# Forgetting attention's bias: from matmuls on TensorE to masked rows added by VectorE, head outputs copied by ScalarE

## Chip, core and metric

One core of one Trainium2 chip runs the whole program. The metric is device time of one execution in microseconds; lower is better. The core's compute engines are TensorE (PE in the profile, with its weight loads as PEld), VectorE (DVE), ScalarE (ACT) and GpSimd (POOL); SyncE (SP) issues most of the transfers. Each engine works through its own queue in order and waits on semaphores for the others. All matrix products of the large blocks are made of three passes over numbers split in two parts: `high` (rounded) and `rest` (what the rounding left).

## What is computed

Two blocks of a network over 256 tokens of width 1024: first a retention block with a feed-forward layer, then a block with a feed-forward layer, a mixer of two branches, a memory attention and another feed-forward layer. The change lies in the second branch of the mixer, the forgetting attention of 8 heads of width 128:

```python
def fox_attention(q, k, v, f_logit):
    scale = 1.0 / math.sqrt(dh)
    c = jnp.cumsum(jax.nn.log_sigmoid(f_logit), axis=1).transpose(0, 2, 1)
    def block(args):                                   # 128 queries
        s = jnp.einsum('bhqd,bkhd->bhqk', qi, k32) * scale
        s = s + ci[..., None] - c[:, :, None, :]       # the bias
        s = jnp.where(kpos[None, :] <= qpos[:, None], s, -jnp.inf)
        p = jax.nn.softmax(s, axis=-1)
        return jnp.einsum('bhqk,bkhd->bqhd', p, v32)
```

The term of the query, `ci`, is the same for a whole row of a softmax and drops out. So a head needs one bias row over the keys, the same for all queries, and the causal mask. The mixer's first branch is a gated recurrence (hgrn2); its normalised output, times a gate, goes through `w_branch_a`.

## The kernel before

**Staging.** The weights come as units of 128x2048 numbers (1 MB) through six slots. SyncE loads unit u when TensorE has used unit u-6; ScalarE makes `high` of it (L1377), VectorE `rest` (L1975), and TensorE multiplies (L829 to L831 in most blocks). In the projection block win2 (36 units, numbered u = 0 to 35 below) TensorE's loop (L1201) does the 24 matmuls of a unit and then small work that a table assigns to it: levels of the recurrence in units 8 to 25, and the heads of the forgetting attention from unit 26 on. `fox(n)` at unit 26+n does the scores of head n (for n < 8) and the output of head n-3. Units 34 and 35 hold outputs only; the last head's output comes inside brA. Tokens lie in two tiles of 128; the scores of a head are 128x384 in one PSUM bank, 128 keys for the first tile of queries, 256 for the second.

**A head.** TensorE first writes the bias: one matmul that spreads row n of `fbias` over all partitions (L1185), then one with an identity in bf16 that adds the causal mask to the two diagonal blocks (L1187), then the scores (L1190). VectorE takes the negative maximum of each tile (L2567), ScalarE the exponential with its sum (L1823). In the next unit VectorE scales the probabilities (`fox_scale`, L2097 to L2103) and transposes them in blocks into `fpT`; SyncE moves these through DRAM (L660 to L667), and the output's matmuls follow (L1198, L1199). VectorE copies the output out of PSUM into `fo` (L2649; head 7 at L2663).

**The order of an engine in unit u**, written out by hand. ScalarE: `high` of unit u+4, a projection's values or in units 29, 31, 33, 35 the tanh of a gate (L1782), in units 32 and 34 `at_high` (L1815), then the exponential of head u-26, and from there the next unit's `high`. VectorE: `fox_scale` of head u-27, `rest` of unit u+4, the maximum of head u-26, in the odd units the gate (L2611), other steps of the first branch's output (L2632 in units 26 and 28, L2640 in 27 and 29), in 32 and 34 `at_rest` (L2646), the copy of `fo`, in 28 and 30 a block transpose of the branch output (L2654).

**The first branch's output** is turned by GpSimd with 16 small transfers a tile (`turn_outputs`, L780; L415) from `oa_squares` to `hg`, split by ScalarE and VectorE into `at_high` and `at_rest`, and multiplied in brA. TensorE waits for both tiles of `at_rest` ahead of brA (L1236, `oa_rest`). The gate of unit 33 also waits for tile 1's 16 transfers, since it is written where `oa_squares` lay (L2608).

**The bias rows.** In unit 7 VectorE makes the running sum `fcum` (L2536 to L2543) and clears `fbias`; in unit 8 ScalarE copies it rounded (L1751) and VectorE adds the rest of the rounding in eight further rows (L2621). GpSimd's other work is the level differences of the recurrence (L743 to L759), up to unit 22 or so. `fcum` lies where `hi`, the recurrence's values, is written by ScalarE at unit 9 and 11 (L1774).

Of the kernel before, what the change touches and what calls it, by code (L numbers as in the profile page):

```python
# [38 lines left out]
P = 128  # L39
# [183 lines left out]
def build(nc, dram, out_dram):  # L223
    ctx = ExitStack()
    with ctx:
# [29 lines left out]
        for name, shape, dt in (  # L255
            ("ident", [P, P], F32), ("identb", [P, P], BF16), ("causal", [P, TT, P], BF16),
# [3 lines left out]
            ("meanvar", [P, TT, 2], F32), ("identr", [P, HH], F32R), ("eps", [P, 2 + 2 * TT], F32), ("negmax", [P, HH, 2], F32),  # L260
# [3 lines left out]
        identr = small["identr"]  # L264
        partsum = small["eps"][:, 2:2 + 2 * TT].rearrange("p (a t) -> p a t", a=2)
        ident, identb, causal = small["ident"], small["identb"], small["causal"]
# [96 lines left out]
        junk_h = place("junk_h", [P, TT, D], F32, area + 38 * KB)  # L363
# [3 lines left out]
        fbias = place("fbias", [P, P + S], F32R, area + 62 * KB)  # L367
# [34 lines left out]
        oa_turn = (sem("oa_blocked"), None, [sem(f"squares_landed{n}") for n in range(2)])  # L402
# [84 lines left out]
        eps_ready = sem("eps_ready")  # L487
        fox_blocked, fox_stored = sem("fox_blocked"), sem("fox_stored")
# [12 lines left out]
        CONSTS1, CONSTS2 = 8, 4  # L501
# [85 lines left out]
        def _(sync):  # L587
# [16 lines left out]
            def load(u):  # L604
# [16 lines left out]
                turn_probabilities(u)  # L621

# [17 lines left out]
            def turn_conv(u):  # L640
# [7 lines left out]
                else:  # L648
# [68 lines left out]
        def _(pool):  # L717
# [15 lines left out]
            pool.dma_start(identb[:, :], dram["c_identb"]).then_inc(consts2_landed, 16)  # L733
# [46 lines left out]
            def turn_outputs(tt):  # L780

                pool.wait_ge(oa_turn[0], tt + 1)
                move_squares(pool, hg[:, tt, :], oa_squares[:, tt, :], S, range(4), oa_turn[2][tt])
# [33 lines left out]
        def _(pe):  # L817
# [383 lines left out]
            for u in range(36):  # L1201
# [23 lines left out]
                for n in FOX_SLOT[u]:  # L1225
                    if n == 0:
# [3 lines left out]
                        pe.wait_ge(sem("fcum_rest"), 2)  # L1230
                        pe.wait_ge(consts1_landed, 16 * CONSTS1)
                        pe.wait_ge(consts2_landed, 16 * CONSTS2)
# [122 lines left out]
        def _(act):  # L1355
# [379 lines left out]
            for u in range(36):  # L1735
# [19 lines left out]
                if half:  # L1755
# [17 lines left out]
                    elif what == "i":  # L1773
                        scaled("win2", j, hi_[:, :, c])  # L1774
# [41 lines left out]
                for n in FOX_SLOT[u]:  # L1816
                    if n < HH:
# [135 lines left out]
        def _(vec):  # L1953
# [4 lines left out]
            def step(ins):  # L1958

                ins.then_inc(mine, 1)  # L1960
                steps[0] += 1
# [130 lines left out]
            def fox_scale(h):  # L2092
# [9 lines left out]
                vec.wait_ge(sem("fox_scaled"), TT * (h + 1))  # L2102
                vec.transpose(fpT[:, h % 3, :].rearrange("p (r m i) -> p r m i", r=4, m=3),  # L2103
# [848 lines left out]
```

## Time and profile before

| | before |
|---|---|
| median of 3 runs (lowest to highest) | 1052.01 us (1051.58 to 1052.37) |
| the profiled execution, time / span | 1051.45 / 1049.6 us |
| TensorE busy | 1042.6 us (99%), 4939 matmuls |
| its weight loads busy | 871.9 us (83%) |
| VectorE busy | 754.1 us (72%), 901 instructions |
| ScalarE busy | 599.0 us (57%), 800 instructions |
| GpSimd busy | 100.4 us (10%), 123 instructions |
| granted TensorE clock | 1.0 of full speed in all 40 slices |
| chain that ended last | PE 98%, DVE 1% |
| DMA | 239.70 MB, mean 228 GB/s |

The span is the time from the first to the last instruction of the profiled execution; the rest of its time lies around it. Busy time is the sum of an engine's instructions without overlaps. The ends of matmuls are modelled, so what a matmul holds TensorE for is read from the distance between starts. A timeline row gives start, duration, engine, line, operation, tiles, shape and count, and in brackets how long the engine was idle before it and who ended that.

### The profile page before, as it was taken

What the parts mean: (1) busy time and instruction counts of PE and PEld (TensorE: products, weight loads), DVE (VectorE), ACT (ScalarE), POOL (GpSimd) and SP (SyncE); (2) the same over time, 40 slices, a digit from 0 to 9 for tenths busy, and PEclk for the clock granted to TensorE, in tenths of its full rate; (3) what the DMA queues carried; (4) which work ended last, traced back from release to release, by engine and by line L of the source; (5) the groups of instructions that cost most, each with busy time, mean ns of one, the idle gap of its engine ahead of it and who ended that gap; (6) DMA issues with size and microseconds to landing.
All of it is one profiled execution on the core that took longest, in us unless ns stands there. A gap on an engine that the chain in (4) does not pass through costs nothing.

```text
span 1049.6 us, 13039 instructions
## 1 busy us (share of the span) xinstructions
PE 1042.6 (99%) x4939; PEld 871.9 (83%) x4939; DVE 754.1 (72%) x901; ACT 599.0 (57%) x800; POOL 100.4 (10%) x123
## 2 busy tenths in 40 slices
PE   9999999999999999999999999999999999999997
PEld 7888888888888888888888888888889988888886
DVE  5768778775787675468888978868788766767642
ACT  6473766765385655448784645555366657565531
POOL 1200000000000000000434501403110000000000
PEclk9999999999999999999999999999999999999999
DMA  9945899985587777558866755877675345777741
GB/s 359 396 140 175 288 296 302 296 272 191 181 280 234 244 235 231 198 182 278 250 186 226 241 161 174 255 248 280 223 264 196 119 165 202 245 233 242 242 160 40
DMA packets 97010, 239.70 MB, mean 228 GB/s; under 512 B 16517, under 2 KB 41269, under 8 KB 96821
## 3 DMA queue, kind: packets, MB, share of 16 engines
q1 hardware_dynamic: 91328, 225.22, 65.3%
q0 software_dynamic: 5184, 13.33, 3.6%
q8 instruction: 39, 0.64, 0.2%
q10 hardware_dynamic: 432, 0.33, 0.1%
q14 instruction: 27, 0.18, 0.0%
HBM read 216.29 MB, written 18.35 MB: 224 GB/s over the span
## 4 chain that ended last, share of the span: by engine, by line
PE 98%; DVE 1%; ACT 0%; issue 0%; DVEq 0%
PE ps L829 24%; PE ps L830 24%; PE ps L831 24%; PE ps L868 5%; PE ps L866 5%; PE ps L867 5%; PE ps L963 1%; PE ps L1153 1%; PE ps L1264 1%; PE ps L1263 1%; PE ps L1262 1%; PE ps L1014 1%; PE ps L1015 1%; PE ps L926 1%; PE ps L925 1%; PE ps L924 1%
## 5 line engine op out<-in xcount | busy, mean ns | idle before, releaser
L1975 DVE TENSOR_TENSOR rest<-raw,high 128x2048 fp32r<-128x2048 f32 x129 | 296.3, 2312 | 76.8 <-ACT high L1377 76.1
L829 PE MATMUL ps<-high,xt_high 128*128 128x512 f32 x824 | 324.4, 394 | 0.2 <-DVE rest L1975 0.2
L830 PE MATMUL ps<-rest,xt_high 128*128 128x512 f32 x824 | 320.8, 389 | 0.0
L831 PE MATMUL ps<-high,xt_rest 128*128 128x512 f32 x824 | 320.8, 389 | 0.0
L1377 ACT ACTIVATE high<-raw 128x2048 fp32r<-128x2048 f32 x129 | 244.6, 1911 | 76.2 <-DMA raw<-in_units_dram 76.0
L829 PEld LDWEIGHTS ps<-high,xt_high 128*128 128x128 f32 x824 | 154.8, 188 | 32.0 <-DVE rest L1975 0.6
L831 PEld LDWEIGHTS ps<-high,xt_rest 128*128 128x128 f32 x824 | 154.7, 188 | 32.2
L830 PEld LDWEIGHTS ps<-rest,xt_high 128*128 128x128 f32 x824 | 154.8, 188 | 30.9
L1980 DVE SCALAR_TENSOR_TENSOR rest<-raw,wgain,high 128x512 fp32r<-128x512 f32 x176 | 119.1, 748 | 35.4 <-ACT high L1381 35.4
L1381 ACT ACTIVATE high<-raw,wgain 128x512 fp32r<-128x512 f32 x176 | 110.9, 717 | 9.3 <-DMA raw<-in_units_dram 9.3
L1637 ACT ACTIVATE act<-ps,recips 128x256 f32<-128x256 f32 x44 | 18.4, 470 | 85.1 <-PE ps L831 85.0
L829 PE MATMUL ps<-high,ht_high 128*128 128x512 f32 x168 | 65.4, 389 | 0.0
L830 PE MATMUL ps<-rest,ht_high 128*128 128x512 f32 x168 | 65.4, 389 | 0.0
L831 PE MATMUL ps<-high,ht_rest 128*128 128x512 f32 x168 | 65.4, 389 | 0.0
L866 PE MATMUL ps<-high,xt_high 128*128 128x512 f32 x152 | 60.6, 398 | 0.0
L868 PE MATMUL ps<-high,xt_rest 128*128 128x512 f32 x152 | 59.4, 391 | 0.0
L867 PE MATMUL ps<-rest,xt_high 128*128 128x512 f32 x152 | 59.2, 389 | 0.0
L1397 ACT ACTIVATE xt_high<-ps 128x512 fp32r<-128x512 f32 x26 | 15.2, 598 | 58.4 <-PE ps L963 53.0
L2324 DVE SCALAR_TENSOR_TENSOR hid<-ps,recips,act 128x256 f32<-128x256 f32 x44 | 19.3, 479 | 39.7 <-ACT act L1637 39.6
L830 PEld LDWEIGHTS ps<-rest,ht_high 128*128 128x128 f32 x168 | 31.5, 188 | 6.6
L829 PEld LDWEIGHTS ps<-high,ht_high 128*128 128x128 f32 x168 | 31.5, 188 | 6.5
L831 PEld LDWEIGHTS ps<-high,ht_rest 128*128 128x128 f32 x168 | 31.5, 188 | 6.5
(375 smaller groups left out, 1473.2 us busy)
## 6 DMA issues: line engine op xcount, KB each, us to landing
raw<-in_units_dram SPq DMA_DIRECT2D x350, 512.0 KB, 4.7
gv_turned<-gv_blocked SPq DMA_DIRECT2D x11, 512.0 KB, 6.8
gv_t<-gv_turned SPq DMA_DIRECT2D x44, 128.0 KB, 3.3
turned<-blocked SPq DMA_DIRECT2D x22, 256.0 KB, 5.3
hid_t<-turned SPq DMA_DIRECT2D x88, 64.0 KB, 4.0
fox_turned<-fqT SPq DMA_DIRECT2D x6, 512.0 KB, 3.1
raw<-in_units_dram SPq DMA_DIRECT2D x8, 256.0 KB, 4.6
fqT<-fox_turned SPq DMA_DIRECT2D x16, 128.0 KB, 4.5
```

Source lines behind the costliest of these rows:

```text
L829: pe.matmul(out, sh, wh, start=first, stop=False)
L830: pe.matmul(out, sh, wr, start=False, stop=False)
L831: mm = pe.matmul(out, sr, wh, start=False, stop=last)
L866: pe.matmul(out, sh, wh, start=first, stop=False)
L867: pe.matmul(out, sh, wr, start=False, stop=False)
L868: mm = pe.matmul(out, sr, wh, start=False, stop=last)
L1377: act.activation(high[:, u % SLOTS, c], raw[:, u % SLOTS, c], ACT.Copy).then_inc(unit_high, 1)
L1381: ins = act.activation(high[:, u % SLOTS, c], raw[:, u % SLOTS, c], ACT.Copy, scale=g[:, k:k + 1])
L1637: act.activation(act_[:, j % 2, tt, :], gate_values[:, tt, :], ACT.Silu, scale=recips[:, c:c + 1])\
L1975: vec.tensor_tensor(rest[:, slot, c], raw[:, slot, c], high[:, slot, c].bitcast(F32), ALU.subtract).then_inc(unit_rest, 1)
L1980: ins = vec.scalar_tensor_tensor(rest[:, slot, c], raw[:, slot, c], g[:, q:q + 1], high[:, slot, c].bitcast(F32), ALU.mult, ALU.subtract)
L2324: ins = vec.scalar_tensor_tensor(hid[:, j % 2, :, tt, :], fold(values[:, tt, :]), recips[:, c + tt:c + tt + 1], fold(act_[:, j % 2, tt, :] ...
```

## The change

It does seven things. The two matmuls of bias and mask go, with their constants `identr` and `identb`, and the scores start their own sum. SyncE stores `fcum`'s eight rows in DRAM during the load of unit 13. GpSimd spreads each head's row over 128 partitions (`spread_bias`), at eight addresses, some free only after unit 25, after head 0's maximum or after head 3's scores, and adds the mask to the diagonal blocks (`mask_bias`). VectorE's maximum becomes `tensor_tensor_reduce`: -(score + bias), written back into PSUM, with its minimum as the negative maximum; it waits for the head's mask. ScalarE's exponential takes the sign back with scale -1. ScalarE takes over the copies of heads' outputs 0 to 6, behind the exponential, and VectorE's block transpose of head h waits for output h-3. The rounding of the bias rows goes, ScalarE's `hi` waits for the stored rows, and `junk_h` moves.

```diff
@@ sync: at the end of a unit's load
+            def store_biases(u):
+                if u == UNIT["win2"] + 13:
+                    sync.wait_ge(sem("fcum_ready"), 1)
+                    for c0, w in ((0, P), (P, S)):
+                        sync.dma_start(fcum_dram[:, c0:c0 + w], fcum[0:HH, 0:w]).then_inc(fcum_stored, 16)
@@ gpsimd
+            def spread_bias(h):
+                pool.dma_start(fbias[h][:, :], fcum_dram[h].partition_broadcast(P)).then_inc(bias_landing(h)[0], 16)
+            def mask_bias(h):
+                pool.wait_ge(*bias_landing(h))
+                d = fbias[h][:, :].rearrange("p (n c) -> p n c", n=3)[:, 0:3:2, :]
+                pool.tensor_tensor(d, d, causal[:, :, :], ALU.add).then_inc(fbias_masked, 1)
...
-                    for tt in range(TT):
-                        turn_outputs(tt)
+                    pool.wait_ge(fcum_stored, 32)
+                    pool.wait_ge(consts1_landed, 16 * CONSTS1)
+                    spread_bias(0)
+                    pool.wait_ge(aux_done, AUX["hgo", 1, TT - 1][0] + 1)
+                    for h in range(1, 6):
+                        spread_bias(h)
+                    for h in range(3):
+                        mask_bias(h)
+                    pool.wait_ge(sem("fox_max"), TT)
+                    spread_bias(6)
+                    for h in range(3, HH - 1):
+                        mask_bias(h)
+                    turn_outputs(0)
+                    pool.wait_ge(aux_done, AUX["fs", HALF - 1][0] + 1)
+                    spread_bias(HH - 1)
+                    mask_bias(HH - 1)
+                    turn_outputs(1)
@@ tensor, fox(n)
                     out = aux(("fs", n))
-                    pe.matmul(out[:, 0:P + S], identr[:, n:n + 1].to_broadcast([P, P]), fbias[:, :], start=True, stop=False)
-                    diagonal = out[:, 0:P + S].rearrange("p (n c) -> p n c", n=3)[:, 0:3:2, :]
-                    pe.matmul(diagonal, identb[:, :], causal[:, :, :], start=False, stop=False)
...
-                        mm = pe.matmul(o, fqT[:, n, tt * P:(tt + 1) * P], fox_tokens(fkT, n, *range(tt + 1)), start=False, stop=(tt == TT - 1))
+                        mm = pe.matmul(o, fqT[:, n, tt * P:(tt + 1) * P], fox_tokens(fkT, n, *range(tt + 1)), start=True, stop=True)
@@ scalar
-                if u == 8:
-                    act.wait_ge(sem("fcum_ready"), 1)
-                    for c0, w in ((0, P), (P, S)):
-                        act.activation(fbias[0:FROWS, c0:c0 + w], fcum[:, 0:w], ACT.Copy).then_inc(sem("fcum_high"), 1)
...
                     elif what == "i":
+                        act.wait_ge(fcum_stored, 32)
                         scaled("win2", j, hi_[:, :, c])
...
-                            ins = act.activation(fp[:, c0:c1], out[:, c0:c1], ACT.Exp,
+                            ins = act.activation(fp[:, c0:c1], out[:, c0:c1], ACT.Exp, scale=-1.0,
...
+                    if n >= 3:
+                        take(("fo", n - 3), fo[:, n - 3, :])
@@ vector
+                if h >= 3:
+                    vec.wait_ge(aux_done, AUX["fo", h - 3][0] + 1)
                 vec.transpose(fpT[:, h % 3, :].rearrange("p (r m i) -> p r m i", r=4, m=3),
...
-                    step(vec.memset(fbias[:, :].bitcast(F32), 0.0))
...
+                        vec.wait_ge(fbias_masked, n + 1)
                         for tt in range(TT):
                             c0, c1 = (0, P) if tt == 0 else (P, P + S)
-                            ins = vec.tensor_reduce(small["negmax"][:, n, tt:tt + 1], src[:, c0:c1], AX_X, ALU.max, negate=True)
-                            ins.then_inc(sem("fox_max"), 1)
+                            vec.tensor_tensor_reduce(src[:, c0:c1], src[:, c0:c1], fbias[n][:, c0:c1], -1.0, -3 * NEG,
+                                                     ALU.add, ALU.min, small["negmax"][:, n, tt:tt + 1])\
+                                .then_inc(sem("fox_max"), 1)
...
-                for n in FOX_SLOT[u]:
-                    if n >= 3:
-                        took(("fo", n - 3), vec.tensor_copy(fo[:, n - 3, :], aux(("fo", n - 3))[:, 0:S]))
```

## Rows read from the trace of the kernel before

**Rows 1.** All waits of TensorE, whole span: total us, times, longest.
```profile
PE ps L988 <- DVE warmth L2130: 1.1, 1, 1.1
PE ps L829 <- DVE rest L1975: 0.2, 1, 0.2
```

**Rows 2.** TensorE's timeline at heads 0, 4 and 6 and at brA.
```profile
631.21 0.34 PE L1185 MATMUL ps<-fbias,identr 128*128 128x384 f32 x1
...
631.51 0.82 PE L1190 MATMUL ps<-fkT,fqT 128*128 128x128 f32 x4
...
657.63 0.34 PE L1185 MATMUL ps<-fbias,identr 128*128 128x384 f32 x1
...
671.79 0.34 PE L1185 MATMUL ps<-fbias,identr 128*128 128x384 f32 x1
...
692.64 0.47 PE L829 MATMUL ps<-high,at_high 128*128 128x512 f32 x1
```

**Rows 3.** ScalarE's timeline in units 31 to 34.
```profile
670.02 1.06 ACT L1782 ACTIVATE gate<-gate 128x1024 f32<-128x1024 f32 x1 [4.21 <-DVE gate L2611]
...
676.57 0.37 ACT L1823 ACTIVATE fp<-ps,negmax 128x128 f32<-128x128 f32 x1 [1.94 <-DVE negmax L2567]
...
676.93 0.47 ACT L1823 ACTIVATE fp<-ps,negmax 128x256 f32<-128x256 f32 x1
677.29 0.20 ACT L1823 ACTIVATION_READ_ACCUMULATOR fp<-ps,negmax 128x1 f32 x1
677.38 1.92 ACT L1377 ACTIVATE high<-raw 128x2048 fp32r<-128x2048 f32 x1
683.51 1.06 ACT L1782 ACTIVATE gate<-gate 128x1024 f32<-128x1024 f32 x1 [4.21 <-DVE gate L2611]
...
685.26 1.91 ACT L1377 ACTIVATE high<-raw 128x2048 fp32r<-128x2048 f32 x1
```

**Rows 4.** VectorE's timeline in units 32 to 34.
```profile
673.71 2.29 DVE L1975 TENSOR_TENSOR rest<-raw,high 128x2048 fp32r<-128x2048 f32 x1 [0.44 <-ACT high L1377]
...
677.59 0.42 DVE L2649 COPY fo<-ps 128x256 f32<-128x256 f32 x1
677.92 0.15 DVE L2097 RECIPROCAL expsum<-expsum 128x2 f32<-128x2 f32 x1
...
679.33 2.29 DVE L1975 TENSOR_TENSOR rest<-raw,high 128x2048 fp32r<-128x2048 f32 x1
...
682.07 1.40 DVE L2611 SCALAR_TENSOR_TENSOR gate<-ps,recips,gains 128x512 f32<-128x512 f32 x2
...
687.20 2.29 DVE L1975 TENSOR_TENSOR rest<-raw,high 128x2048 fp32r<-128x2048 f32 x1 [0.44 <-ACT high L1377]
689.41 1.22 DVE L2646 TENSOR_TENSOR at_rest<-hg,at_high 128x1024 fp32r<-128x1024 f32 x1
```

**Rows 5.** The maximum's line: durations ns (min/median/max), first and last start, forms.
```profile
L2567 DVE TENSOR_REDUCE negmax<-ps x16: 279/347/416, 634.9 to 681.7; 128x1 f32<-128x128 f32 x8, 128x1 f32<-128x256 f32 x8
```

**Rows 6.** GpSimd: two timelines beside VectorE's, a line's durations, a spread's landing time.
```profile
560.04 1.89 POOL L759 TENSOR_TENSOR he_next<-hb 128x1024 f32<-128x1024 f32 x1
...
560.87 3.21 DVE L1975 TENSOR_TENSOR rest<-raw,high 128x2048 fp32r<-128x2048 f32 x1
...
664.83 7.93 POOL L415 DMA_DIRECT2D hg<-oa_squares  x16 [5.45 <-DVE oa_squares L2654]
...
L743 POOL TENSOR_TENSOR he_cross<-hb x2: 602/604/607, 505.5 to 564.1; 128x256 f32<-128x256 f32 x2
...
gains<-in_gain_mix_pre_dram POOLq DMA_DIRECT2D x1, 512.0 KB, 4.2
```

**Rows 7.** Timelines of SyncE's queue and of ScalarE in units 8 and 9.
```profile
506.18 2.38 SPq L637 DMA_DIRECT2D fqT<-fox_turned  x4
509.99 0.83 SPq L616 DMA_DIRECT2D raw<-in_units_dram  x2
...
517.24 1.27 ACT L1682 ACTIVATE hi<-ps,recips 128x512 f32<-128x512 f32 x2 [2.15 <-PE ps L831]
```

More of the change, by code:

```diff
@@ L255, in build @@
         for name, shape, dt in (
-            ("ident", [P, P], F32), ("identb", [P, P], BF16), ("causal", [P, TT, P], BF16),
+            ("ident", [P, P], F32), ("causal", [P, TT, P], BF16),
             ("levelmask", [P, MASKS], U8),
@@ L259, in build @@
             ("recips", [P, TT * len(NORMS)], F32), ("moments", [P, TT, 12], F32),
-            ("meanvar", [P, TT, 2], F32), ("identr", [P, HH], F32R), ("eps", [P, 2 + 2 * TT], F32), ("negmax", [P, HH, 2], F32),
+            ("meanvar", [P, TT, 2], F32), ("eps", [P, 2 + 2 * TT], F32), ("negmax", [P, HH, 2], F32),
             ("expsum", [P, HH, 2], F32), ("crossref", [P, TT * HALF], F32), ("lb", [P, 4, HH], F32), ("total", [P, TT * HALF], F32)):
@@ L263, in build @@
             at = -(-marks[name][1] // 32) * 32
-        identr = small["identr"]
         partsum = small["eps"][:, 2:2 + 2 * TT].rearrange("p (a t) -> p a t", a=2)
-        ident, identb, causal = small["ident"], small["identb"], small["causal"]
+        ident, causal = small["ident"], small["causal"]
         levelmask = small["levelmask"]
@@ L362, in build @@
         fones = place("fones", [FROWS, S], F32, area + 40 * KB)
-        junk_h = place("junk_h", [P, TT, D], F32, area + 38 * KB)
+        junk_h = place("junk_h", [P, TT, D], F32, area + 24 * KB)
         at_high = place("at_high", [P, KC, S], F32R, area + 38 * KB)
         at_rest = place("at_rest", [P, KC, S], F32R, area)
-        fbias = place("fbias", [P, P + S], F32R, area + 62 * KB)
+        fbias = [place(f"fbias{n}", [P, P + S], F32, area + at) for n, at in
+                 enumerate((62 * KB, *(38 * KB + 1536 * n for n in range(5)), 62 * KB, 54 * KB))]
         junk_m = place("junk_m", [P, TT, NB], F32, area + 8 * KB)
@@ L400, in build @@
         fox_turned = nc.dram_tensor("fox_turned", (8, P, TT * NB), F32, kind="Internal").ap()
-        oa_turn = (sem("oa_blocked"), None, [sem(f"squares_landed{n}") for n in range(2)])
+        oa_turn = (sem("oa_blocked"), None, [sem(f"oa_landed{n}") for n in range(2)])
         mem_turn = (sem("mem_blocked"), [sem(f"mem_turned{n}") for n in range(2)])
@@ L487, in build, with bias_landing @@
         eps_ready = sem("eps_ready")
+        fcum_dram = nc.dram_tensor("fcum_rows", (HH, P + S), F32, kind="Internal").ap()
+        fcum_stored, fbias_masked = sem("fcum_stored"), sem("fbias_masked")
+        fbias_landed = [sem(f"fbias_landed{n}") for n in range(5)]
+        def bias_landing(h):
+            return (fbias_landed[h], 16) if h < 2 else (fbias_landed[2], 64) if h < 6 else (fbias_landed[h - 3], 16)
         fox_blocked, fox_stored = sem("fox_blocked"), sem("fox_stored")
@@ L500, in build @@
         rope_landed = sem("rope_landed")
-        CONSTS1, CONSTS2 = 8, 4
+        CONSTS1, CONSTS2 = 8, 3
         ROOT_ORDER = (("ret", 0),) + tuple((name, tt) for names in (
@@ L621, in load @@
                 turn_probabilities(u)
+                store_biases(u)
             def turn_fox(u):
@@ L732, in _ @@
             pool.dma_start(wf_raw[:, :, :], dram["w_flog"].rearrange("p (k n) -> p k n", k=KC)).then_inc(consts2_landed, 16)
-            pool.dma_start(identb[:, :], dram["c_identb"]).then_inc(consts2_landed, 16)
             def clear_scores(hf):
@@ L778, in differences, with turn_outputs @@
                             clear_scores(1)
-            def turn_outputs(tt):
+            def spread_bias(h):
[4 more added lines that the diff above has]
+                pool.tensor_tensor(d, d, causal[:, :, :], ALU.add).then_inc(fbias_masked, 1)
+            def turn_outputs(tt, quarters=range(4)):
                 pool.wait_ge(oa_turn[0], tt + 1)
-                move_squares(pool, hg[:, tt, :], oa_squares[:, tt, :], S, range(4), oa_turn[2][tt])
+                move_squares(pool, hg[:, tt, :], oa_squares[:, tt, :], S, quarters, oa_turn[2][tt])
             for n, name in enumerate(GAINS):
@@ L1229, in _ @@
                             pe.wait_ge(fox_landed[2 + k], 2 * 4 * 16)
-                        pe.wait_ge(sem("fcum_rest"), 2)
-                        pe.wait_ge(consts1_landed, 16 * CONSTS1)
-                        pe.wait_ge(consts2_landed, 16 * CONSTS2)
                     fox(n)
@@ L2344, in _ @@
             ffn("upA", "downA", "ffn1_pre", "win2")
-            vec.tensor_tensor(identr[:, :], ident[:, 0:HH], ident[:, FROWS - HH:FROWS], ALU.add).then_inc(sem("identr_ready"), 1)
             vec.wait_ge(sem("wf_high"), 1)
@@ L2616, in _ @@
                     fox_log_sigmoids()
-                if u == 8:
-                    vec.wait_ge(sem("fcum_high"), 2)
-                    r = slice(FROWS - HH, FROWS)
-                    for c0, w in ((0, P), (P, S)):
-                        vec.tensor_tensor(fbias[r, c0:c0 + w], fcum[r, 0:w], fbias[r, c0:c0 + w].bitcast(F32), ALU.subtract)\
-                            .then_inc(sem("fcum_rest"), 1)
                 if u in (26, 28):
@@ L2836, in constants @@
     tok = ORDER
-    out = {"c_ident": np.eye(P, dtype=f32), "c_identb": np.eye(P, dtype=f32).astype(np.dtype("bfloat16"))}
+    out = {"c_ident": np.eye(P, dtype=f32)}
     at = tok.reshape(TT, P)
```

## Prediction

> **What bounds the kernel now.** First the list of TensorE's waits over the whole span: it has two lines, 1.3 us together [rows 1]. Every other wait in TensorE's program was over before TensorE came to it. So TensorE's own work sets the time, and each microsecond that is taken from it is gained, as long as all those waits stay early. The list doesn't say how early they are. That must be read from the timelines of the engines that release them, and here it decides the case.
>
> Second, TensorE's timeline at the forgetting attention's heads [rows 2]: head 0's bias matmul starts at 631.21 and its first score matmul at 631.51, so the two instructions ahead of the scores (spread bias, causal mask) hold TensorE for 0.30 us. It happens eight times, once in each unit from 26 to 33. Two units with a score and an output group take 671.79 - 657.63 = 14.16 us. The first matmul of brA starts at 692.64.
>
> Third, the same stretch on ScalarE and VectorE [rows 3, 4]. In each unit u they follow each other in a written order: ScalarE makes `high` (L1377), VectorE `rest` (L1975) and then the maximum (L2567), in odd units VectorE the gate (L2611) and ScalarE its tanh (L1782), then ScalarE the exponential (L1823), and at once the next `high`. The tanh of units 31 and 33 lie 683.51 - 670.02 = 13.49 us apart: this ring needs less than TensorE's 14.16 for two units, but it is behind TensorE and not paced by it. Its steps touch: `high` at 677.38 runs right behind the exponential of 676.57, `rest` at 679.33 right behind that, the gate at 682.07 behind the maximum, the tanh 0.04 us behind the gate. The `rest` at 673.71 and at 687.20 each waited 0.44 us for ScalarE's `high`.
>
> The ring ends in a wait of TensorE that shows in no list. `oa_rest` (L1236) stands before brA, and its second count comes from L2646, which starts at 689.41 and, at the 1.22 us of its row, ends at 690.63 [rows 4]. TensorE starts brA at 692.64: it passes this wait with 2.0 us to spare. The weights are no such wait: ScalarE and VectorE split unit u+4 while TensorE works on unit u.
>
> **The change part by part.** The sum is made against the profiled execution: span 1049.6, 1.85 around it, 1051.45; the median of the runs shown, 1052.01, is 0.56 above.
>
> TensorE loses 8 x 0.30 = 2.4 us [rows 2]. Nothing is added to it; the score matmuls' weights now load behind a 512-column matmul in place of a 256-column one, so they are no less covered. It would come to brA at 690.2.
>
> ScalarE gets the copies of heads' outputs 0 to 6, each behind the exponential of its unit and ahead of the next `high`. Such a copy isn't in the trace. The nearest row is the 128x256 exponential from PSUM, which moves the engine from 676.93 to 677.29, 0.36 us [rows 3]. I take 0.36; the low end is 0.33, VectorE's step over its own 128x256 copy, from 677.59 to 677.92 [rows 4], and 0.47 (the row's whole duration) the high one. Copies 0 to 4 lie ahead of the last `high` that L2646 waits for (its start is 685.26): 5 x 0.36 = 1.8 us, range 1.6 to 2.3, all in the ring, since `high`, `rest` and the maximum follow without a gap. They wait for TensorE nowhere: output group n-3 is done right behind score group n.
>
> VectorE loses seven copies of 0.42 us. The one at 677.59 stands between at_rest and the scaling of head 6, which starts at 677.92 and ends just before 679.33, while ScalarE's `high` (677.38 + 1.92 = 679.30) ends at the same moment [rows 3, 4]: taking it from VectorE leaves `rest` waiting for `high`. In odd units it stands behind the gate, while ScalarE works. I count 0 for it.
>
> The sixteen maxima become sixteen instructions that add the bias, write the sum back to PSUM and reduce. The reductions last 279 ns (128 columns) and 416 ns (256), first at 634.9, last at 681.7 [rows 5]; one with a second operand and an output isn't in the trace. Low end 0: 128 columns more cost 137 ns, so the engine runs at one column per 1.07 ns, and VectorE's copy of 256 columns out of PSUM, which does write, also lasts 0.42 [rows 4]. High end: 1.07 ns more for each column, 384 x 1.07 = 0.41 us a head. For reading a sum out of the engine ScalarE has a row of its own, 0.20 us at 677.29, from which 0.09 to the next start [rows 3]. I take 0.10 us for each instruction, nearest to that, 0.20 us a head. All eight pairs are in the ring (the maximum of head 0 gates the exponential that `high` 27 follows): 8 x 0.20 = 1.6 us, range 0 to 3.3.
>
> That ScalarE row is a shape, not VectorE's price. The Trainium skill (VectorE: DVE Perf Modes, section "Two Vector instructions with no wait between them") says that a VectorE instruction that also writes out its accumulator is really two, the second a read of the accumulator; no row here shows one. By it the extra cost is above zero, which speaks against the change; the sum stands without it.
>
> GpSimd gets eight masks of 128x256 (the nearest row, two SBUF inputs, 128x256: 602 to 607 ns) and eight spreads of 192 KB. The spreads of heads 1 to 5 start at TensorE's end of unit 25, one unit before 631.21, near 626; the nearest such transfer, 512 KB spread over the partitions, landed in 4.2 us [rows 6]. The masks of heads 0 to 2 are then done by 635, when the first maximum starts, and 3 to 6 follow by 642, the last of which is wanted after 675. VectorE waits for none. But a mask and a VectorE instruction keep each other off: GpSimd's subtraction ran from 560.04 to 561.93, and VectorE's `rest`, begun at 560.87, took 3.21 us in place of 2.29 [rows 6]. Four or so masks fall into 635 to 642, where VectorE has little rest. Price of one collision: nothing to 0.6 us; I take one whole, 0.6, range 0 to 1.2. The Trainium skill (SBUF — State Buffer, section "Who interferes with whom") tells it as a lock: whichever of a GpSimd read and a VectorE instruction with two SBUF inputs starts first keeps the shared ports to its end. The rows agree, 0.9 us over.
>
> On GpSimd's queue the squares of tile 1 (16 issues, 7.93 us, from 664.83) now stand behind mask 7, which is spread behind the squares of tile 0 and lands near 664 to 668 [rows 6]. They would land near 680; the gate of unit 33 wants them at 682 before, 685 after. Nothing, but the reserve is 5 us at most.
>
> The early part is hidden. SyncE's two stores of the bias rows go behind its four of 506.18, which end at 508.56, and the next load is issued at 509.99; ScalarE's `hi` (L1774), which now waits for them, starts at 517.24 [rows 7]. What leaves (two ScalarE copies, two subtractions and a memset in units 7 and 8) lies where TensorE waits for nothing: 0.
>
> Sum: L2646 ends at 690.63 + 1.8 + 1.6 + 0.6 = 694.63, and with 0.1 for the semaphore TensorE starts brA at 694.7 in place of 692.64. The 2.4 us turn into an idle TensorE of 4.5 us before brA, and the end moves by +2.1: span 1051.7, profiled run 1053.55, median **1054.1**. Behind brA TensorE meets the same work as before, so the delay stays.
>
> **The rivals.**
> - *The ring is not lengthened.* ScalarE waited 4.2 us ahead of each tanh [rows 3]; if the copies fell into its idle time and the reductions cost nothing, L2646 would stay at 690.63 and brA start at 690.7: -1.9, or -2.4 if the copies taken from VectorE shorten the ring. 1049.6 to 1050.1. For it: those 4.2 us of idle time. Against: it lies ahead of the tanh and the exponential, and the copy stands behind them.
> - *Only the copies count.* Reductions at the old price and no collision: 690.63 + 1.8 + 0.1 = 692.5, brA as before, -0.1: 1051.9. TensorE's gain is gone exactly. For it: the column rate in [rows 4, 5]. This is the case that isn't slower; it decides from 0.02 us per reduction downward.
> - *The new reduction takes two steps a column*: 0.41 us a head, 3.3 in place of 1.6, and the collisions double: 1056.4 to 1057.
> - *The gain isn't there*: TensorE's 0.30 could be shown by starts alone and not be lost. That changes nothing while brA waits for the ring.
>
> **How the numbers follow.** The ring decides, at 0 to 0.15 us a reduction and any number of collisions: 0.62, own range 1052.5 to 1056.2. Only the copies: 0.15. Not lengthened: 0.12. Two steps a column: 0.11. The range 1049.6 to 1057.2 takes in all but the edges. A measurement of this kernel can't tell less than 0.2%, 2.1 us, from no change, and the forecast lies on that bound: of the first case half is slower by more, half within. Slower 0.31 + 0.11 = 0.42, faster 0.11 (nearly all of the unlengthened ring), same 0.47.
>
> **What would show it.** Right: in TensorE's list of waits, which had no such line, one of 2 to 7 us before brA, released by L2646's successor; no bias matmuls and eight units shorter by 0.30; the tanh of units 31 and 33 over 14 us apart; `rest` waiting for `high` in even units too; seven ScalarE copies of 0.35 to 0.47; a GpSimd mask beside a VectorE instruction that is 0.3 to 0.6 too long. Wrong: TensorE without a wait there (the ring had reserve that these rows don't show), a maximum that waits for its mask, a gate of unit 33 that waits for the squares, or a reduction beyond 0.7 us.

## The result and the profile after

The changed kernel takes a median of 1054.07 us, the kernel before 1051.90 beside it (15 runs of each): the ratio is 1.002, with a 95% interval of 1.0013 to 1.0027, so slower by 2.2 us. One run of the fifteen took 1162.22 us at a granted clock of 0.85 and is left out of the ratio; the others lie between 1052.88 and 1055.53. The profiled execution took 1054.56 (span 1052.4) against 1051.45 (span 1049.6).

TensorE's waits in the changed kernel (us in total, times, longest), to be read against [rows 1]:

```profile
PE ps L869 <- DVE at_rest L2675: 2.9, 1, 2.9
PE ps L1028 <- DVE warmth L2165: 1.1, 1, 1.1
PE ps L869 <- DVE rest L2008: 0.2, 1, 0.2
```

The two old lines are the same, and there is one new line, with the releaser that the prediction named: VectorE's `at_rest`, ahead of brA. It is 2.9 us and not 4.5. TensorE's timeline of the changed kernel around it, against [rows 2]:

```profile
690.06 0.59 PE L1235 MATMUL ps<-fpT,fv 128*128 128x256 f32 x2
690.49 0.38 PE L1236 MATMUL ps<-fpT,fv 128*128 128x128 f32 x2
693.75 0.50 PE L869 MATMUL ps<-high,at_high 128*128 128x512 f32 x1 [2.88 <-DVE at_rest L2675]
694.09 0.48 PE L870 MATMUL ps<-rest,at_high 128*128 128x512 f32 x1
694.37 0.63 PE L871 MATMUL ps<-high,at_rest 128*128 128x512 f32 x1
694.80 0.63 PE L869 MATMUL ps<-high,at_high 128*128 128x512 f32 x1
...
697.36 0.54 PE L869 MATMUL ps<-high,at_high 128*128 128x512 f32 x1
697.73 0.39 PE L870 MATMUL ps<-rest,at_high 128*128 128x512 f32 x1
```

brA starts at 693.75, 1.11 us later than in [rows 2]. TensorE was there earlier: the last output's matmul in front of brA starts at 690.49, and before the change at

```profile
692.50 0.38 PE L1199 MATMUL ps<-fpT,fv 128*128 128x128 f32 x2
```

That is 2.01 us. This trace runs 0.38 us behind the other already at an instruction ahead of the heads (VectorE's copy `ha`, which starts at 620.99 and at 620.61 before). So TensorE did lose the 2.4 us (2.01 + 0.38), and of the 1.11 only 0.7 arose here. And then comes something that no step of the prediction had: from 694.37 to 697.36 the eight matmuls start 0.43 us apart, and from 697.73 on 0.23. Windows of the changed kernel (the stretch and its length, busy time of PE, PEld, DVE, ACT, POOL with the number of instructions, then the granted clock, DMA share and GB/s):

```profile
690.00:694.00 4.00, 1.11 (x6) 0.83 (x6) 3.73 (x3) 3.25 (x4) 0.00 (x0) 1.00 0.87 271
694.00:698.00 4.00, 4.00 (x12) 3.09 (x12) 4.00 (x4) 0.74 (x1) 0.00 (x0) 0.57 0.99 318
698.00:702.00 4.00, 4.00 (x20) 3.37 (x19) 1.79 (x3) 2.14 (x5) 0.00 (x0) 1.00 0.11 40
```

The same window of the kernel before:

```profile
694.00:698.00 4.00, 4.00 (x20) 3.29 (x19) 3.08 (x4) 2.63 (x4) 0.00 (x0) 1.00 0.58 224
```

Twelve matmuls in place of twenty: for most of this window TensorE had 1.2 GHz in place of 2.4, just after it had stood idle for 2.88 us. From the start of brA to the end of the span are 1052.4 - 693.75 = 358.65 us, before 1049.6 - 692.64 = 356.96: **1.7 us, the price of the low clock**. So the span's +2.8 is 0.4 ahead of the heads, 0.7 in the ring and 1.7 in the clock behind it. Of the fourteen runs, the six with a mean clock of 0.997 took 1054.07 to 1055.53, the eight at 0.998 to 1.0 1052.88 to 1054.89: not every run pays the whole of it.

ScalarE of the changed kernel, against [rows 3]:

```profile
672.09 1.06 ACT L1813 ACTIVATE gate<-gate 128x1024 f32<-128x1024 f32 x1 [4.27 <-DVE gate L2646]
...
679.40 0.47 ACT L1854 ACTIVATE fp<-ps,negmax 128x256 f32<-128x256 f32 x1
679.75 0.20 ACT L1854 ACTIVATION_READ_ACCUMULATOR fp<-ps,negmax 128x1 f32 x1
679.85 0.38 ACT L1449 ACTIVATE fo<-ps 128x256 f32<-128x256 f32 x1
680.11 1.92 ACT L1411 ACTIVATE high<-raw 128x2048 fp32r<-128x2048 f32 x1
...
686.30 1.06 ACT L1813 ACTIVATE gate<-gate 128x1024 f32<-128x1024 f32 x1 [4.27 <-DVE gate L2646]
```

The two tanh are 14.21 us apart, 0.72 more than before. The copy lasts 0.38, but moves the engine by 680.11 - 679.85 = 0.26 only. VectorE of the changed kernel, at head 0 and at the end of the ring, against [rows 4]:

```profile
635.41 0.28 DVE L2601 CUSTOM_DVE_ANT_0 ps<-ps,fbias 128x128 f32<-128x128 f32 x1
635.62 0.13 DVE L2601 DVE_READ_ACCUMULATOR2_ANT negmax<- 128x1 f32 x1
635.62 0.46 DVE L2601 CUSTOM_DVE_ANT_0 ps<-ps,fbias 128x256 f32<-128x256 f32 x1
636.00 0.13 DVE L2601 DVE_READ_ACCUMULATOR2_ANT negmax<- 128x1 f32 x1
...
637.78 1.21 DVE L2134 TENSOR_SCALAR fp<-fp,expsum 128x128 f32<-128x128 f32 x2
...
682.07 2.29 DVE L2008 TENSOR_TENSOR rest<-raw,high 128x2048 fp32r<-128x2048 f32 x1 [0.70 <-ACT high L1411]
...
690.27 2.29 DVE L2008 TENSOR_TENSOR rest<-raw,high 128x2048 fp32r<-128x2048 f32 x1 [0.71 <-ACT high L1411]
692.48 1.22 DVE L2675 TENSOR_TENSOR at_rest<-hg,at_high 128x1024 fp32r<-128x1024 f32 x1
```

The new reduction lasts 0.28 and 0.46 us, hardly more than the 0.28 and 0.42 of [rows 5], and beside each stands a second record of 0.13 for its accumulator. That agrees with the section of the Trainium skill that the prediction weighed (VectorE: DVE Perf Modes). The second record starts together with the next instruction, though, so it hardly holds the engine. But ScalarE's exponential waits for it; this is head 0's:

```profile
636.17 0.37 ACT L1854 ACTIVATE fp<-ps,negmax 128x128 f32<-128x128 f32 x1 [1.80 <-DVE negmax L2601]
```

It starts 0.04 us behind the end of the last such record (636.00 + 0.13) and 0.09 behind the end of the reduction itself (635.62 + 0.46). `rest` now waits 0.71 for ScalarE's `high` (0.44 before), in the even unit 32 it waits too (0.70 at 682.07, nothing before), and `at_rest` ends at 693.70. GpSimd of the changed kernel, against [rows 6]:

```profile
637.01 2.52 POOL L803 TENSOR_TENSOR fbias<-fbias,causal 128x256 f32<-128x256 f32 x3
639.71 2.61 POOL L803 TENSOR_TENSOR fbias<-fbias,causal 128x256 f32<-128x256 f32 x1 [0.18 <-DMA fbias<-fcum_rows]
...
664.42 0.66 POOL L803 TENSOR_TENSOR fbias<-fbias,causal 128x256 f32<-128x256 f32 x1 [3.22 <-DMA fbias<-fcum_rows]
666.19 7.84 POOL L415 DMA_DIRECT2D hg<-oa_squares  x16 [1.10 <-DVE oa_squares L2680]
```

A mask alone lasts 0.66 us. Three of them beside VectorE's scaling of 637.78 made that 1.21 in place of 0.55, and the one of 639.71, beside VectorE's `rest`, itself lasted 2.61. The squares of tile 1 are issued at 666.19, no gate waits for them, and no maximum waits for a mask.

### The profile page after: what moved, and what is told of

It is laid out like the page before. It is cut to its first block, busy times and chain, and to the rows that moved or that the text cites. A ratio compares the mean times of both kernels' runs of the same rounds, so it can differ in the third digit from the quotient of the medians.

```text
span 1052.4 us, 13049 instructions
## 1 busy us (share of the span) xinstructions
PE 1042.4 (99%) x4923; PEld 871.8 (83%) x4923; DVE 753.3 (72%) x906; ACT 600.3 (57%) x805; POOL 114.2 (11%) x138
## 4 chain that ended last, share of the span: by engine, by line
PE 92%; DVE 3%; ACT 2%; issue 2%; POOL 0%; DVEq 0%; ACTq 0%
PE ps L869 22%; PE ps L871 22%; PE ps L870 22%; PE ps L908 5%; PE ps L906 5%; PE ps L907 5%; PE ps L1003 1%; ACT high L1411 1%; PE ps L1193 1%; DVE rest L2008 1%; PE ps L1298 1%; PE ps L1297 1%; PE ps L1296 1%; PE ps L1054 1%; PE ps L1055 1%
```

## The experiments

Each stands against the kernel before, timed beside it. First, the change was taken apart.

**TensorE's gain alone.** The two matmuls are left out of the kernel before, and the scores start their own sum:

```diff
-                    pe.matmul(out[:, 0:P + S], identr[:, n:n + 1].to_broadcast([P, P]), fbias[:, :], start=True, stop=False)
-                    pe.matmul(diagonal, identb[:, :], causal[:, :, :], start=False, stop=False)
...
+                        mm = pe.matmul(o, fqT[:, n, tt * P:(tt + 1) * P], fox_tokens(fkT, n, *range(tt + 1)), start=True, stop=True)
```

> The kernel before without its 16 bias and mask matmuls and with nothing in their place; it leaves out the bias and the causal mask of the forgetting attention. Theory (the wait before brA bounds the gain): TensorE comes to brA at 690.2, VectorE's at_rest still ends at 690.6, so TensorE waits 0.4 to 0.5 us there and the time falls by 1.9 us, to about 1050.0. Rival (only starts are moved, the 0.30 us a head are not lost by TensorE): no change, within 0.5 us. Second rival (no wait bounds it): -2.4 us.

Measured: 1050.35 against 1051.81, ratio 0.9984 (0.9975 to 0.9993). Beside the two lines of [rows 1] its list of TensorE's waits has this one:

```profile
PE ps L829 <- DVE at_rest L2643: 0.2, 1, 0.2
```

2.4 us were taken from TensorE and 1.5 came out in the median. In this trace `ha` starts at 621.54, 0.93 us later than in that of before, though nothing ahead of it was changed, and brA starts at 691.64, 1.00 earlier: between the two TensorE gained 1.93 us, with a wait of 0.2 in it for an `at_rest` that is no later than before once the 0.93 is taken off (it starts at 690.36 against 689.41). So the ring's spare 2.0 us bound the gain, as read from [rows 2, 4]. Why the median shows 0.5 us less than that was not found. The 0.38 of the changed kernel is no cost of its early part: in the five traces of kernels made from the one before (itself among them) `ha` starts between 620.61 and 621.54, in the nine made from the changed one between 620.54 and 621.41.

**The copies alone**, on ScalarE in the kernel before:

```diff
+                    if n >= 3:
+                        take(("fo", n - 3), fo[:, n - 3, :])
...
+                if h >= 3:
+                    vec.wait_ge(aux_done, AUX["fo", h - 3][0] + 1)
...
-                        took(("fo", n - 3), vec.tensor_copy(fo[:, n - 3, :], aux(("fo", n - 3))[:, 0:S]))
```

> The kernel before with only the copies of heads' outputs 0 to 6 moved from VectorE to ScalarE. Theory: five copies of 0.26 us lie in the ring, at_rest ends at 690.6 + 1.3 = 691.9, still before TensorE's 692.6: no wait, the time unchanged within 0.5 us, the tanh of units 31 and 33 lie 14.0 us apart in place of 13.5. Rival (the copies fall into ScalarE's idle time): the tanh stay 13.5 apart and at_rest ends at 690.6. Second rival (the copies alone cost the 2 us): +2 us and a wait before brA.

Measured: 1052.30 against 1051.81, ratio 1.0002 (0.9994 to 1.0011), no difference. ScalarE's timeline of this kernel:

```profile
670.97 1.06 ACT L1782 ACTIVATE gate<-gate 128x1024 f32<-128x1024 f32 x1 [4.21 <-DVE gate L2615]
685.00 1.06 ACT L1782 ACTIVATE gate<-gate 128x1024 f32<-128x1024 f32 x1 [4.21 <-DVE gate L2615]
```

14.03 us for two units in place of 13.49: 0.27 a copy, the step of 0.26 that the row showed. The ring took that from its spare time, and brA started without a wait.

**The change without the copies**, which go back to VectorE:

```diff
-                        take(("fo", n - 3), fo[:, n - 3, :])
...
+                        took(("fo", n - 3), vec.tensor_copy(fo[:, n - 3, :], aux(("fo", n - 3))[:, 0:S]))
```

> The changed kernel with the copies of heads' outputs 0 to 6 back on VectorE, behind at_rest, as before. Theory (five ScalarE copies of 0.26 us lengthen the ring): at_rest ends 1.3 us earlier than in the changed kernel, TensorE waits 1.6 us in place of 2.9 before brA, and as after the wait of 1.6 us in the held kernel the clock stays at 1.00, which gives back another 1.7 us: 1054.1 - 1.3 - 1.7 = 1051.1. Rival (the ring is bound by VectorE alone, so the copies on VectorE cost as much): 1054, the wait still near 2.9 us.

Measured: 1051.70 against 1051.89, ratio 0.9998 (0.9989 to 1.0007). The tanh are 685.39 - 671.72 = 13.67 apart: 0.54 less than in the changed kernel, 0.27 a copy again, and 0.18 more than before the change, so the new reduction costs 0.09 us a head. The clock stays at 1.0. TensorE waits 0.4 for `at_rest`, where 1.6 was expected, and 1.0 in a new place, at 679.02, for head 4's probabilities, which go through DRAM to be turned (`fpT` from `fp_turned`). The two together are near the 1.6; what it stood still for at head 4 it no longer waits for ahead of brA.

**The change with the old reduction**, on scores without bias and mask:

```diff
-                            ins = act.activation(fp[:, c0:c1], out[:, c0:c1], ACT.Exp, scale=-1.0,
+                            ins = act.activation(fp[:, c0:c1], out[:, c0:c1], ACT.Exp,
...
-                            vec.tensor_tensor_reduce(src[:, c0:c1], src[:, c0:c1], fbias[n][:, c0:c1], -1.0, -3 * NEG,
-                                                     ALU.add, ALU.min, small["negmax"][:, n, tt:tt + 1])\
+                            vec.tensor_reduce(small["negmax"][:, n, tt:tt + 1], src[:, c0:c1], AX_X, ALU.max, negate=True)\
```

> The changed kernel with the old reduction in place of the one that adds the bias; it leaves bias and mask out of the scores, all transfers and masks still run. Theory (the new reduction costs 0.05 to 0.11 us a head in the ring, not the 0.20 forecast): at_rest ends 0.4 to 0.9 us earlier, the wait is 2.0 to 2.5 us; 1053.2 to 1053.6 if the clock still falls, 1051.6 if it holds. Rival (0.20 us a head as forecast): the wait is 1.3 us and the time 1050.8.

Measured: 1052.60 against 1051.89, ratio 1.0009 (0.9999 to 1.0018). The wait before brA falls from 2.9 to 2.2 us, 0.7 for eight heads, 0.09 each once more. The time lies between the two that were expected: the clock held in the profiled execution (1.00 in all windows from 690 to 702), yet that took 1052.69 and not 1051.6. Its `ha` starts 0.42 us later than in the trace of the changed kernel (621.41 against 620.99); the rest of the difference is open.

**The change without GpSimd's masks**:

```diff
-                pool.tensor_tensor(d, d, causal[:, :, :], ALU.add).then_inc(fbias_masked, 1)
...
-                        vec.wait_ge(fbias_masked, n + 1)
+                        vec.wait_ge(*bias_landing(n))
```

> The changed kernel without GpSimd's eight mask instructions; the spreads stay and VectorE waits for their landing; it leaves out the causal mask. Theory (one mask holds VectorE's scaling of head 0 for 0.66 us and the first rest for 0.1): the scaling is back to 0.55 us, at_rest ends 0.7 to 0.8 us earlier, the wait is 2.1 to 2.2 us. Rival (the longer scaling has another cause, such as the spreads' transfers): it stays at 1.2 us and the wait at 2.9 us.

Measured: 1052.40 against 1051.89, ratio 1.0007 (0.9998 to 1.0016). The scaling is back at 0.55 us and the wait at 2.25. In the profiled execution, 1054.11, the clock fell a few matmuls later; TensorE's timeline of this kernel:

```profile
693.35 0.50 PE L868 MATMUL ps<-high,at_high 128*128 128x512 f32 x1 [2.25 <-DVE at_rest L2674]
...
694.38 0.40 PE L869 MATMUL ps<-rest,at_high 128*128 128x512 f32 x1
694.61 0.52 PE L870 MATMUL ps<-high,at_rest 128*128 128x512 f32 x1
694.93 0.63 PE L868 MATMUL ps<-high,at_high 128*128 128x512 f32 x1
```

With the plain maxima a wait of 2.2 left it up, so a wait of this length sometimes costs the clock and sometimes not; the ten runs spread from 1051.74 to 1054.11.

**The wait without the change.** Does an idle TensorE before brA bring the low clock by itself? In the kernel before, the subtraction that ends in tile 1's `at_rest` is made three or five times more (and its result is the same):

```diff
+                    for _ in range(3 * tt):
+                        step(vec.tensor_tensor(dst, src, at.bitcast(F32), ALU.subtract))
+                        settle()
```

> The kernel before, its second at_rest instruction of VectorE preceded by three equal ones, each waited for (3 x 1.2 us), so that TensorE waits before brA; all else as before. Theory (a TensorE that has idled runs at half its clock for a while): at_rest ends at 694.3, a wait of 1.7 us, and then either the clock holds (+1.7 us) or it falls as in the changed kernel (+1.7 + 1.7 = +3.4 us). Rival (the slow clock comes from something else in the change): +1.7 us with the clock at 1.00.

> The same with five instructions (5 x 1.2 us). Theory: at_rest ends at 696.7, TensorE waits 4.1 us, then runs at half its clock for some 3.4 us, as in the changed kernel after 2.9 us: +4.1 + 1.7 = +5.8 us. Rival (the slow clock comes from something else in the change): +4.1 us with the clock at 1.00.

Measured: 1053.53 with three, ratio 1.0017 (1.0007 to 1.0026), and 1057.59 with five, ratio 1.0058 (1.0045 to 1.0072). TensorE's timeline with three more, and under it that with five more:

```profile
694.63 0.50 PE L829 MATMUL ps<-high,at_high 128*128 128x512 f32 x1 [1.58 <-DVE at_rest L2649]
694.97 0.40 PE L830 MATMUL ps<-rest,at_high 128*128 128x512 f32 x1
```

```profile
697.09 0.50 PE L829 MATMUL ps<-high,at_high 128*128 128x512 f32 x1 [4.09 <-DVE at_rest L2649]
...
698.06 0.63 PE L829 MATMUL ps<-high,at_high 128*128 128x512 f32 x1
698.49 0.63 PE L830 MATMUL ps<-rest,at_high 128*128 128x512 f32 x1
```

From brA's start to the end of the span are 1051.6 - 694.63 = 357.0 us with three, as in the kernel before, and 1055.7 - 697.09 = 358.6 with five, as in the changed one: 1.58 us of idle time cost nothing behind them, 4.09 cost 1.6, with matmuls 0.43 us apart. The other runs of the two agree: with five the mean clock was 0.996 or 0.997 in all four (1057.45 to 1059.14), with three 0.998 to 1.0 in all ten (1053.29 to 1054.45), and both medians lie where they were expected, at +1.7 and +5.8. Nothing of the change is in this kernel, so it is the idle time that brings the low clock, and neither GpSimd nor the new reduction.

**The changed kernel without the idle time.** The other way round: useless matmuls (fp32, 128x512, into the free bank of the last head's output) stand between head 7's output and the wait for `at_rest`, six or three of them:

```diff
+            _, bank, used = AUX["fo", HH - 1]
+            pe.wait_ge(aux_taken[bank], used)
+            for _ in range(6):
+                pe.matmul(ps[:, bank, :], fkT[:, 4, 0:P], fkT[:, 4:6, :].rearrange("p h s -> p (h s)"), start=True, stop=True)
             pe.wait_ge(sem("oa_rest"), 2)
```

> The changed kernel with six matmuls of no use (128x512 fp32, some 0.45 us each by the columns of the outputs' matmuls) ahead of TensorE's wait before brA, so that TensorE works while it would wait; at_rest comes as late as in the change. Theory (2.9 us of idle TensorE cost a second price in clock): the wait shrinks to under 0.5 us, brA starts at the same 693.8, the clock stays at 1.00, and the time falls by 1.7 us to 1052.4. Rival (the slow clock comes from something else at that place, or costs nothing in the end): 1054.

> The changed kernel with three useless fp32 matmuls of 128x512 between head 7's output and the wait for tile 1's at_rest (they leave nothing out; their result is overwritten). Six of them took 5.3 us in the run before this one (12 records), so three take 2.4 to 2.7 us and fill the changed kernel's wait of 2.9 us almost wholly, without going past it. If the wait itself is all that the change costs (the first theory), branch A starts when it started before and the time is that of the changed kernel, 1054.1. If the 1.7 us after the wait is the clock's, which falls because TensorE has stood idle, branch A starts when it did (within 0.3 us), its first matmuls run 0.23 us apart with the granted clock at 1.00, and the time is 1052.4 (1052.1 to 1052.8), the wait that is left 0.2 to 0.6 us.

Measured with six: 1056.53, ratio 1.0041 (1.0029 to 1.0054), a miss: the six last 4.75 us, more than the wait that they were to fill, and push brA to 696.98. The clock stays up nevertheless, and from there to the end of the span are 357.3 us. With three: 1053.26 against 1051.76, ratio 1.0019 (1.0009 to 1.0029). TensorE's timeline with three:

```profile
691.74 2.74 PE L1273 MATMUL ps<-fkT 128*128 128x512 f32 x6
693.92 0.79 PE L869 MATMUL ps<-high,at_high 128*128 128x512 f32 x1
694.55 0.40 PE L870 MATMUL ps<-rest,at_high 128*128 128x512 f32 x1
694.78 0.40 PE L871 MATMUL ps<-high,at_rest 128*128 128x512 f32 x1
```

brA starts 0.17 us later than in the changed kernel, and from its start to the end of the span are 1051.2 - 693.92 = 357.3 us: 1.4 of the 1.7 us are back. Its matmuls run 0.23 apart from the second on; the first takes 0.63 to the second (0.34 in the changed kernel), which is the 0.3 that is missing. The profiled executions differ by 1.3 us (1053.26 against 1054.56). The median is only 0.8 below the changed kernel's, 0.5 above the range that was expected: its runs lie between 1052.69 and 1056.70, and why some are so long was not found.

These two are weaker than the pair before them. In both executions TensorE had already waited for head 4's probabilities (1.04 us at 678.76 with three, 1.14 at 679.22 with six), which the changed kernel's trace does not show, and so came later to the place in front of brA. With three, its last output ends at 691.52 + 0.38 = 691.90 and `at_rest` at 692.44 + 1.22 = 693.66, so without the useless matmuls it would have stood idle for some 1.8 us and not 2.9 (an estimate from these rows), a length after which the clock fell in one trace here (1.89) and held in another (2.2). They agree with the idle time as the cause; what shows it is the kernel before with three and with five.

**A version that keeps the gain.** If the ring's end sets brA, tile 1's split into `at_high` and `at_rest` can stand ahead of the weights' `high` and `rest` in turn 34 of ScalarE and of VectorE, and the copies behind the next `high`. ScalarE's side of the two:

```diff
+                if u == 34:
+                    act.wait_ge(oa_turn[2][tt], 256)
...
+                    act.activation(dst, src, ACT.Copy).then_inc(sem("oa_high"), 1)
                 split_to(UNIT["win2"] + u + 5)
+                if u > 29:
+                    take(("fo", u - 30), fo[:, u - 30, :])
```

> The changed kernel with tile 1 of the first branch split first in unit 34: ScalarE's at_high ahead of high, VectorE's at_rest ahead of rest. Theory (TensorE's end is set by the wait for at_rest before brA): at_rest ends near 690.8 in place of 693.7, the wait shrinks from 2.9 us to under 0.3, the clock holds, and the full saving of TensorE shows: 1054.1 - 2.8 - 1.7 = 1049.6, 2.2 us under the kernel before. Rival (the squares of tile 1 or the weights come too late): a wait of another releaser in TensorE's list, and above 1051.

Measured, the split first alone: 1051.68 against 1051.89, ratio 1.0 (0.9992 to 1.0009), where 1049.6 was expected. brA did start without a wait, at 690.83. But the list of TensorE's waits had a new line:

```profile
PE ps L1235 <- DMA fpT<-fp_turned: 0.8, 1, 0.8
```

It is at 697.32, for head 7's probabilities: SyncE stores them at 689.69, the changed kernel at 689.59, but TensorE now wants them at 696.55 (697.32 less the wait) in place of 700.94. In the kernel before they were stored at 686.79 and used at 698.19. From brA's start to the end of the span are 1049.3 - 690.83 = 358.5 us, 1.5 more than before: 1.1 of them come at this output (brA's matmuls go on at 698.00, 7.17 behind brA's start, in place of 6.12), and 0.4 between 67 and 89 us behind brA's start, which was not looked into. The clock is no part of it: it is 1.00 from 690 to 1044, and the 0.67 from 1044 on lies where TensorE has no matmul left.

> The changed kernel with only the copies moved behind the next unit's high, the order before brA as in the change. Theory: as with the copies back on VectorE, at_rest ends 1.2 us earlier than in the changed kernel; a wait of 1.4 to 1.7 us before brA, clock 1.00, near 1051.4. Rival (a copy behind high delays the tanh or the exponential as much): at_rest ends as in the changed kernel, 1054.

Measured, the late copies alone: 1051.91 against 1052.16, ratio 0.9998 (0.9989 to 1.0007), with runs from 1051.10 to 1053.92, the profiled one the longest. The wait for `at_rest` is gone, and this stands in TensorE's timeline:

```profile
679.38 0.70 PE L1235 MATMUL ps<-fpT,fv 128*128 128x256 f32 x2 [1.89 <-DMA fpT<-fp_turned]
...
680.70 0.63 PE L870 MATMUL ps<-rest,xt_high 128*128 128x512 f32 x1
681.13 0.63 PE L871 MATMUL ps<-high,xt_rest 128*128 128x512 f32 x1
```

So the second limit is the probabilities' way through DRAM, and the low clock followed its wait of 1.89 too. It isn't the same in every execution: of the nine traces of kernels made from the changed one, TensorE waits for head 4's probabilities in five (0.35 to 1.89 us) and not in four, that of the changed kernel itself among these; in the five made from the kernel before it never does. Where TensorE waits there, its wait ahead of brA is shorter by as much, which may decide whether the clock falls; that could be why the runs of one kernel spread so far, but no run here shows it.

> The changed kernel with tile 1 of the branch split first in unit 34, and each ScalarE copy of a head's output moved behind the next unit's high. Theory (the same ring sets at_rest and the probabilities of head 7, whose transfer was the new wait of 0.8 us in the split-first kernel; the copies are out of the ring behind high): the tanh lie 13.7 us apart in place of 14.2, probabilities leave 1.2 us earlier, no wait before brA and none or under 0.3 us for head 7, clock 1.00: 2.1 to 2.4 us under the kernel before, 1049.6. Rival (the transfers of probabilities are slow by themselves, delayed by others): TensorE waits for fpT again, near 1 us, time 1051 to 1051.7.

Measured, both: **1050.31 against 1052.16, ratio 0.9985 (0.9976 to 0.9994)**, span 1047.8. The one new line among its waits of TensorE:

```profile
PE ps L1235 <- DMA fpT<-fp_turned: 0.4, 1, 0.4
```

It beats both kernels: head 7's probabilities are stored at 688.20, brA starts at 690.79, and from there to the end of the span are 357.0 us. The 0.4 is head 4's, at 677.86; for head 7 there is no wait. Of TensorE's 2.4 us 1.9 come out; the time is 0.7 above the 1049.6 that was expected.

## Why the forecast came out

The total, 1054.1 against 1054.07, is better than its steps, and that is luck: the forecast had brA 1.4 us too late, and it had nothing for the clock behind it, which cost up to 1.7. The profiled execution, against which the sum was made, came to 1054.56, 1.0 above the sum's 1053.55; the median lies lower because not every run pays the whole of the clock.

- **What bounds the kernel, and where the gain goes**: right. TensorE lost the 2.4 us, with no wait but the one named; the ring's 2.0 us of spare time, read from [rows 2, 4], is what the kernel without the bias matmuls ran into.
- **The copies**: right in kind, too dear. 0.36 was the step of an exponential behind which an accumulator is read; the copy's step is 0.26 to 0.27, below the 0.33 that was its low end. Five in the ring are 1.35 us, not 1.8.
- **The new reduction**: 0.09 us a head in place of 0.20, so 0.7 in place of 1.6. The nearest row, ScalarE's read of its accumulator, was the wrong shape for it: VectorE's second record stands beside the next instruction. The 0.09 is made of two parts: the 256-column reduction is 0.04 longer, and the exponential starts 0.09 behind its end in place of 0.04 (635.58 behind 634.93 + 0.61 before the change), since it waits for that record.
- **The collision**: right, 0.66 us in one place (1.21 for 0.55); without masks the wait is 0.63 shorter.
- **The ring's sum**: 1.35 + 0.7 + 0.66 = 2.7 us in place of 4.0. From head 0's exponential to the end of `at_rest` the traces show 57.53 against 55.05, 2.5 more, to which the 0.1 of head 0's own reduction comes. So brA was 0.7 late and not 2.1. The wait was 2.9 and not 4.5; counted as in the forecast, from where brA would have started (690.49 and the 0.14 that lay between these two starts before) to where it did, it was 3.1.
- **"Behind brA TensorE meets the same work as before, so the delay stays"**: this step failed. The work was the same, but TensorE did its first matmuls at 1.2 GHz, and the delay grew by 1.7 us. 0.7 + 1.7 = 2.4, near the 2.1 that was forecast for the ring alone. The second price of an idle TensorE, its clock, was a term that the sum did not have.
- **Hidden parts**: right by the trace, where no wait for squares, spreads, stores or masks shows and in the even units too `rest` waited for `high`. Only the masks and the copies were tried alone.
- **The rivals**: "only the copies count" lies 2 us below what was measured, yet it was nearer to the ring than the forecast was: the ring alone gives 0.7, the rival -0.1, the forecast 2.1. "Not lengthened" and "two steps a column" are out, the latter by 0.09 against 0.41 us a head. "The gain isn't there" is out too: with the bias matmuls alone left out, TensorE gained 1.93 us up to brA.
- **The range of the first case**, 1052.5 to 1056.2: its low end does not follow from its terms. Copies at 1.6 with reductions and collision at nothing give 1051.7, lower than "only the copies count" with its 1051.9. The result did not hang on it.

## What to carry to other kernels

Before work is taken from the engine that bounds a kernel, read how early each of its waits is over: that spare time, here 2.0 us, caps the gain, and behind the first limit there can be a second, here the probabilities' way through DRAM. A wait that opens in front of TensorE costs more than its length once the clock falls behind it, so cost the idle time twice, with and without that. For an instruction that joins a chain take the step from one start to the next of the same kind of instruction, without what is read out behind it, and not its duration.

## What the runs showed of the hardware

- Idle times of TensorE and the granted clock behind them: 1.58 us left it at 2.4 GHz, as 2.2 did once; 1.89, 2.25, 2.88 and 4.09 were followed by 1.2 GHz, with 1.7 us lost behind the 2.88 and 1.6 behind the 4.09. Shorter ones, 0.77 to 1.14, left it up as well. Where TensorE did useless matmuls in that time, brA as late or 3 us later, the clock stayed up, but in these two traces the idle time would have been under 2 us.
- A VectorE instruction that combines two inputs, writes 256 columns back to PSUM and reduces them takes 0.46 us, the plain reduction 0.42; its accumulator's read, 0.13, lies beside the next instruction, and what waits for the reduced value starts 0.04 behind the end of that read.
- A GpSimd addition of 128x256 takes 0.66 us alone and up to 2.61 beside VectorE's `rest`, which kept its length (2.25); beside the masks a scaling of VectorE took 1.21 in place of 0.55. The Trainium skill (SBUF — State Buffer, section "Who interferes with whom") says that whichever starts first blocks the other, and these rows agree: here it was each engine in turn.
